# Down weights of the experts asked for through ScalarE's DMA queue in place of SyncE's

**Profile.** The page is one execution under the profiler, slowest core; times in us unless marked ns, Lnnn a source line. Parts: engine busy times, 40 slices in busy tenths (PEclk is TensorE's granted clock), DMA queues, the critical chain, the costliest instruction groups (busy, mean ns, idle before and its releaser), DMA issues.

```text
span 1001.4 us, 12484 instructions
## 1 busy us (share of the span) xinstructions
PE 970.7 (97%) x4934; PEld 635.8 (63%) x4934; DVE 566.9 (57%) x880; ACT 413.9 (41%) x647; POOL 83.8 (8%) x72
## 2 busy tenths in 40 slices
PE   8999999999999999989999999999999999998986
PEld 6888888887888888879988534343434343434322
DVE  5677767898999966876986532323333222322222
ACT  7744553444454343666684423222322222222223
POOL 0122003313322030000000000000000000000000
PEclk9999999999999999999999999999999999999998
DMA  9987559996778975545558999999999999999995
GB/s 328 392 304 259 179 169 358 316 305 218 273 255 279 322 269 180 207 159 203 176 188 340 373 422 424 428 427 428 429 427 425 428 429 427 426 428 426 429 422 238
DMA packets 77071, 328.33 MB, mean 328 GB/s; under 512 B 5212, under 2 KB 5376, under 8 KB 61520
## 3 DMA queue, kind: packets, MB, share of 16 engines
q1 hardware_dynamic: 74976, 323.68, 82.9%
q0 software_dynamic: 1888, 3.54, 1.4%
q10 hardware_dynamic: 144, 0.26, 0.1%
HBM read 326.39 MB, written 1.07 MB: 327 GB/s over the span
## 4 chain that ended last, share of the span: by engine, by line
PE 71%; DMA 14%; DVE 9%; ACT 4%; issue 2%; SPq 0%; DVEq 0%; ACTq 0%
PE bank L1076 16%; DMA ep<-in_w_expert_down 9%; PE bank L1103 8%; PE bank L586 6%; PE bank L589 6%; PE bank L583 6%; DMA ep<-in_w_expert_gate_up 5%; PE bank L667 4%; PE bank L769 4%; DVE wlo L1724 3%; PE bank L1045 3%; DVE ada_acc L1711 2%; PE bank L671 2%; PE bank L774 2%; PE bank L643 2%
## 5 line engine op out<-in xcount | busy, mean ns | idle before, releaser
L1724 DVE TENSOR_TENSOR wlo<-raw,whi 128x2048 fp32r<-128x2048 f32 x88 | 201.3, 2296 | 68.8 <-ACT whi L1189 68.8
L1076 PE MATMUL bank<-ep,XT 128*64 128x512 f32 x1024 | 234.3, 597 | 5.6 <-DMA ep<-in_w_expert_gate_up 5.3
L1189 ACT ACTIVATE whi<-raw 128x2048 fp32r<-128x2048 f32 x88 | 167.0, 1910 | 76.1 <-PE bank L589 33.7
L1076 PEld LDWEIGHTS bank<-ep,XT 128*64 128x64 f32 x1024 | 70.5, 137 | 139.1 <-issue 135.3
L1103 PE MATMUL bank<-ep,HT 128*64 128x512 f32 x496 | 112.5, 594 | 4.3 <-DMA ep<-in_w_expert_down 4.3
L583 PE MATMUL bank<-whi,hh 128*128 128x512 f32 x224 | 87.9, 392 | 1.2 <-ACT whi L1196 1.2
L586 PE MATMUL bank<-wlo,hh 128*128 128x512 f32 x224 | 87.3, 390 | 0.2 <-DVE wlo L1733 0.2
L589 PE MATMUL bank<-whi,hl 128*128 128x512 f32 x224 | 87.3, 390 | 0.0
L1626 ACT ACTIVATE Y<-bank 64x512 fp32r<-64x512 f32 x62 | 36.7, 591 | 117.8 <-DVE bank L2427 117.1
L1103 PEld LDWEIGHTS bank<-ep,HT 128*64 128x64 f32 x496 | 35.4, 137 | 72.1 <-issue 71.2
L667 PE MATMUL bank<-f,whi 128*128 128x512 f32 x224 | 79.4, 398 | 0.0
(11 more groups left out here) (385 smaller groups left out, 1576.9 us busy)
## 6 DMA issues: line engine op xcount, KB each, us to landing
ep<-in_w_expert_gate_up SPq DMA_DIRECT2D x47, 2048.0 KB, 34.3
ep<-in_w_expert_down SPq DMA_DIRECT2D x24, 2048.0 KB, 35.4
raw<-in_w_in SPq DMA_DIRECT2D x41, 1024.0 KB, 6.2
ep<-in_w_expert_gate_up SPq DMA_DIRECT2D x34, 1024.0 KB, 9.1
raw<-in_w_ff SPq DMA_DIRECT2D x32, 1024.0 KB, 6.1
raw<-in_w_ada SPq DMA_DIRECT2D x24, 1024.0 KB, 6.7
ep<-in_w_expert_down SPq DMA_DIRECT2D x15, 1024.0 KB, 12.5
raw<-in_w_out SPq DMA_DIRECT2D x8, 1024.0 KB, 7.2
```

The costliest lines, as they stand in the source:

```text
L1076: m = e.matmul(b[64 * w:64 * w + 64, :], K.XT[:, j % 5, k, :], K.weights(i)[:, o:o + 512], start=k == 0, stop=k == 7)
L1189: e.activation(whi[K.ring(n)][:, :], raw[h.raw][:, :], ACT.Copy).then_inc(S["hi"], 1)
L1724: e.tensor_tensor(wlo[K.ring(n)][:, :], raw[h.raw][:, :], whi[K.ring(n)][:, :].bitcast(F32), ALU.subtract).then_inc(S["lo"], 1)
```

**Old kernel.**

| what | value |
|---|---|
| median of 3 executions | 1004.02 us (1003.85 to 1004.17) |
| the profiled execution, its own time | 1003.31 us |
| span in the trace | 1001.4 us |
| TensorE (PE) busy | 970.7 us, 97% |
| VectorE (DVE) busy | 566.9 us, 57% |
| ScalarE (ACT) busy | 413.9 us, 41% |
| DMA read from memory | 326.39 MB, 327 GB/s over the span |
| SyncE's queue (q1) | 323.68 MB, 82.9% of 16 engines' span |
| ScalarE's queue (q10) | 0.26 MB, 0.1% |
| gate-up pairs: 47 of 2 MB | 34.3 us from issue to landing, median |
| down pairs: 24 of 2 MB | 35.4 us from issue to landing, median |
| chain that ended last | PE 71%, DMA 14%, DVE 9%, ACT 4% |

**Computes.**

```python
D_MODEL, SEQ, N_EXPERTS, D_EXPERT = 1024, 256, 32, 512
...
    def run_block(args):
        xb, e = args
        return (jax.nn.silu(xb @ w_gate[e]) * (xb @ w_up[e])) @ w_down[e]
```

**Modification.** A piece number i with i % 6 == 2 is the first half of a down pair. From piece 44 on, which is the seventh expert, ScalarE asks for these pairs in its own loop over the experts: after its work on the gate-up result of expert j it asks for the down weights of expert j + 2. It waits for the same count of used pieces as SyncE did, and signals the same semaphore. SyncE leaves these pairs out and goes on asking for everything else in the same order; the last two experts' down weights, which are loaded in single pieces, stay with SyncE.

```diff
+    def by_scalar(self, i, count):
+
+        return count == 2 and i % 6 == 2
...
                 gate_up(j)
                 if gathers:
                     gathered(j // 4 + 1, 3)
+                load_down(j + 2)
         return count
+
+    def load_down(j):
+        i = K.piece_of[j, "d", 0] if j < NE else 0
+        if (i, 2) in K.transfers and K.by_scalar(i, 2):
+            n = len(K.ebuf)
+            e.wait_ge(S["eused"], i + 2 - n)
+            sem, _ = K.loaded(i)
+            e.dma_start(K.epair[i % n // 2][:, :], K.experts[i][0]).then_inc(sem, 16)
...
     for i, count in K.transfers:
-        if len(early) <= i < K.n_static:
+        if len(early) <= i < K.n_static and not K.by_scalar(i, count):
             load_fixed(i, count)
```

**Forecast.** The prediction took the DMA weight stream to set the end, with a tail of about 14.5 us after it. Its terms summed to minus 0, plus 0, giving 1004.0 us, range 1000.8 to 1007.5 us.

**Effect.** Run time went up by 0.71%.

The changed kernel takes 1011.81 us (median of 7 executions, 1008.86 to 1014.51), the kernel before 1004.28 us (7 executions, 1003.85 to 1005.82). The ratio is 1.0071, with a 95% interval of 1.006 to 1.0082: slower by 0.7%, some 7 us. The profiled execution of the changed kernel took 1013.13 us, its span is 1011.3 us against 1001.4 us.

What follows compares the result with a forecast made beforehand.

Steps and rivals of the forecast that it cites:

- The DMA's rate stays, and the engines don't run dry.: Expert weight stream from 615 us: 426 to 428 GB/s without a hole; about six of 11 pair buffers still have requests outstanding.
- The landing at 986.92 us: End of the weight stream: the last down piece lands then, 39.72 us after its request, followed by a 14.5 us tail.
- The strongest rival: Two queues taking turns in the DMA engines: stream at 424 instead of 428 GB/s, kernel 1007.5 us; slower overall had chance 0.22.
- the gain of 2 to 3 us from turn-taking: Two queues taking turns in the DMA engines might instead gain 2 to 3 us; faster overall had chance 0.20.
- Down pairs land some 20 us earlier, gate-up up to 10 us later.: Weight stream: down pairs in their own queue land some 20 us earlier, gate-up up to two pairs, 10 us, later.
- The last 6 MB stay with SyncE, in the same order, with the same tail. Sum: minus 0, plus 0.: End of the stream: last 6 MB keep queue, order and the tail of about 14.5 us, so the change's effect is zero.
- 13.2 us an expert for TensorE and 14.7 for the DMA: Expert loop: TensorE asks for down pairs 13.2 us apart; an expert's 6.29 MB take 14.7 us of DMA at 428 GB/s.
- ScalarE's issue: ScalarE's expert loop: one issue per expert, 328 ns in the median, ahead of work with microseconds of slack.

**Why the prediction was wrong.**

The forecast was 1004.0 us, no change, with a range of 1000.8 to 1007.5 us. The measured time is 1011.81 us, 0.7% slower than before.

**The main cause.** In their own queue the down weights land ahead of gate-up weights that TensorE needs earlier. TensorE waits for gate-up in mid-stream and is left with work that doesn't fit before the stream's end: its last down multiplication begins at 995.43 us for 987.06 us in the traces, while the last weights land only 1.1 us later. That the end decides was shown by two runs: with only the first 15 down pairs through ScalarE the kernel took 1005.36 us, no measurable change; with only the last 9 it took 1011.29 us, the whole loss.

**The arithmetic, from the changed kernel's trace.** TensorE's last wait ended at 921.29 us, with the second gate-up pair of expert 26; the kernel before multiplied with the same weights at 905.89 us, 15.4 us earlier. The down pairs of experts 25, 26 and 27 had overtaken this pair and were there by then or all but there (the last two had been asked for at 895.39 and 907.88 us and land 14.5 us after the request): 6 pieces ahead of their turn. A piece is 1.05 MB, 2.45 us at 428 GB/s, so TensorE had 14.7 us to make up.

The last down multiplication needs two pieces, and the first of them is number 33 in the order of use after that pair. With 6 pieces there, 27 remain, 66.2 us; the piece landed at 987.8 us. TensorE needed 74.1 us to reach the multiplication, at 995.43 us, 7.6 us behind the piece. Of this 2.4 us are the lower clock of the block right after the wait (6.01 us for 3.6). The rest is lead that TensorE couldn't make up: in order, 33 pieces take 80.9 us to land, and TensorE's work in that stretch took 71.7 us (74.1 - 2.4), so it gained 9.2 of the 14.7 us. That leaves 5.5 us, with the clock 7.9 us for the 7.6 measured. In the kernel before the multiplication began 0.14 us after its piece landed, at 986.92 us; the piece came 0.9 us later in the changed kernel, which makes up the rest of the 8.4 us by which the multiplication moved. The clock's share is worked out from rows; no run isolated it.

**The DMA's rate stays, and the engines don't run dry.** Right. The stream ran at 427 to 428 GB/s in the middle, as before, and its last weights landed at 990.6 us against 989.5 us, in a trace where the experts' first matmul already began 1.5 us later. The landing at 986.92 us that the prediction took for the last is that of the last piece but one; its reasoning doesn't hang on it. The strongest rival, a stream slowed to 424 GB/s by two queues taking turns, did not happen; its direction came true for another reason. Nor did the gain of 2 to 3 us from turn-taking that the prediction allowed for, without a row for it.

**Down pairs land some 20 us earlier, gate-up up to 10 us later.** Right in kind and nearly in size: 14.5 us after the request for 35.4 us, 20.9 us earlier, and 40.9 us for 34.3 us, 6.6 us later. The Trainium skill's page "DMA: Bandwidth & Descriptors", section "Queues, rings and completion order", says that a DMA engine takes turns between the queues that have work, packet by packet. The trace agrees in kind: a down pair, asked for behind 40 us of gate-up, is through in 14.5 us. The same page of the Trainium skill says in its section "Issuing engines are not separate DMA queues" that issuing from several engines saves the issue time at most. The unchanged 428 GB/s agree.

**"The last 6 MB stay with SyncE, in the same order, with the same tail. Sum: minus 0, plus 0."** This is the step that failed. The prediction saw that TensorE would wait for gate-up earlier, and put this at nothing because the DMA engines would not run dry. It took for granted that TensorE, which waited for the DMA at the end, would still do so. The transfers do end at nearly the same time, 1.1 us later; but time that TensorE loses waiting for overtaken weights has to be made up before the stream ends, and here it wasn't: the last down multiplication began 8.4 us later. In the kernel before, weights come in the order of use, so with the last pieces only one multiplication is left. In the changed kernel TensorE waited for no weights in the last 74 us before that multiplication, and was behind them all the same. The prediction had both numbers that mattered, 13.2 us an expert for TensorE and 14.7 for the DMA, and did not ask whether 1.5 us an expert makes up 10 us in the experts that are left.

**ScalarE's issue.** It was held to be harmless, and it was: 353 ns in the median, 386 at most, and 15 such requests in the first part of the stream cost nothing that could be measured.

**What the lead and the balance of the queues do.** With ScalarE asking one expert ahead in place of two the kernel took 1009.25 us: about 4.5 us lost in place of 7, with the lead cut by one down pair. (The intervals of the two losses touch.) The second gate-up pair of expert 26 was then used 4.5 us earlier, at 916.81 us, and the last down multiplication began 4.2 us earlier. From that pair to that multiplication TensorE needed 74.1 us in the changed kernel, 74.4 us here and 73.5 us with only the last 9 down pairs moved: once it no longer waits, the time at which this pair lands sets the end. With every other pair through ScalarE, gate-up and down alike, the kernel took 1009.23 us. Balanced queues in the order of use still lose 4 us, as two successive pairs then share the rate and land together, the first one late: near the end such a pair landed at 975.6 and 975.8 us.

**What to carry to other kernels.**

Where one stream of weights is the limit, as here, a single queue in the order of use brings the piece needed next soonest; a second queue added no bandwidth here (427 to 428 GB/s with one and with two) and let pieces overtake. Overtaking cost nothing measurable where the consumer was faster than the stream and had enough of it left to catch up. So compare what the consumer gains in a piece, times the pieces that remain, with the transfer time of the bytes that have overtaken. And check at the end of the stream who is waiting: transfers that finish at the same time are not a kernel that finishes at the same time.

**What the runs showed of the hardware that was not expected.**

A wait for weights can cost twice. In the changed kernel the 4.48 us wait before 921.29 us was followed by gate-up matmuls of up to 1113 ns, where the median of all is 592 ns: about half of full speed, the lower of the clock's two levels, 1.2 for 2.4 GHz. The granted clock around it:

```profile
917.00:921.00 4.00, 0.00 (x0) 0.00 (x0) 1.40 (x6) 0.67 (x2) 0.00 (x0) 0.78 0.99 414
921.00:928.00 7.00, 6.71 (x22) 2.04 (x24) 0.23 (x1) 0.38 (x1) 0.00 (x0) 0.64 1.02 433
928.00:935.00 7.00, 7.00 (x37) 2.72 (x34) 2.33 (x4) 1.18 (x2) 0.00 (x0) 1.00 0.99 424
```

It falls in the wait and is back at 1.00 after the slow block. The kernel before waited 9.6 us in sum, for 12.6 us, but in waits of at most about 1.3 us, and its clock stayed at 1.00 from 600 to 985 us. The length of one wait doesn't settle it: in the changed kernel a wait of 2.21 us was followed by slow matmuls, while with every other pair through ScalarE waits of 2.80 and 2.90 us were followed by blocks at full clock, 3.65 us long.

A down pair did not get half of the DMA, though it was alone in its queue: 2.1 MB in 14.5 us are 145 GB/s, a third of 428. Equal turns would have moved it in 9.8 us, so either the start takes several microseconds or the turns aren't equal; no run tells which. Two rows bear on it: a transfer of 64 KB by SyncE landed in 1.8 us in this trace, though not in this stage, and with every other pair through ScalarE, where both queues were deep, gate-up pairs landed after 34.5 us from one and 33.7 us from the other, about alike.

The changed kernel also spreads more, 5.7 us between its fastest and slowest execution against 2.0 us before (7 executions each; 20 other executions of the kernel before spread 3.4 us). The mean granted clock was 0.993 in the fastest and 0.987 in the slowest; what makes executions differ stays open.
